# Separate on-chip buffers for the GLA half of the sample-state update in a two-layer hybrid decoder

## The diff under test

With `SAMPLE_SPLIT` on, the GLA pass (`mi` = 1) takes other buffers than the HGRN2 pass: its decay, key, query and value go to `St2` and its partial outputs to `St3` (HGRN2 keeps `St0` and `St1`), its two state buffers are `Sxre` and `Snxim` (HGRN2 keeps `xin1` and `xin2`), and its product buffer is `mix1` seen as f32 (HGRN2 keeps `xin0`). `Sxre`, `Snxim` and `St0` to `St3` are also used by the S5 sample step that follows. The arithmetic is the same.

```diff
--- before.py
+++ after.py
@@ -29,6 +29,7 @@
 ENG_M4 = 'dve'
 HILO = True
 RMS1 = True
+SAMPLE_SPLIT = True
 ENG_BD = 'dve'
 ENG_S1 = 'pool'
 ENG_S2 = 'pool'
@@ -1379,6 +1380,16 @@
             for mi, (K, st_in, st_out, G, mixcols) in enumerate((
                     (64, st_hg, hgs, a.GA, slice(0, 384)),
                     (32, st_gl, gls, a.GB, slice(384, 768)))):
+                if mi == 1 and SAMPLE_SPLIT:
+                    bh = V(SB.t[2].t[0:96, :].rearrange("p (a b) -> p a b", a=8), SB.t[2])
+                    obh = SB.t[3][0:96, 0:64]
+                    obh2 = SB.t[3][0:96, 64:128]
+                    flat = "p a b -> p (a b)"
+                    s0bufs = [V(SB.xre.t[:, :, :].rearrange(flat), SB.xre), V(SB.nxim.t[:, :, :].rearrange(flat), SB.nxim)]
+                    S1v = fview(mixb[1])
+                else:
+                    s0bufs = [xin[1][:, :], xin[2][:, :]]
+                    S1v = xin[0][:, :]
                 for j in range(3):
                     cx.dma("gq", bh[:, j, 0:K], V(scr_s[mi][j].t.rearrange("b (h k) -> (b h) k", h=6), scr_s[mi][j]))
                 cx.dma("gq", bh[:, 3, :], V(scr_s[mi][3].t.rearrange("b (h v) -> (b h) v", h=6), scr_s[mi][3]))
@@ -1388,17 +1399,18 @@
                 for half in range(4):
                     ks = slice(half * KH, (half + 1) * KH)
                     a_, kk_, q_, v_ = bh[:, 0, ks], bh[:, 1, ks], bh[:, 2, ks], bh[:, 3, :]
-                    S0a = (xin[1], xin[2])[half % 2]
-                    cx.dma("sync", S0a[0:96, 0:KV], st_in[l, :, half * KV:(half + 1) * KV])
-                    cx.tt("dve", S0a[0:96, 0:KV].re(s3, k=KH), S0a[0:96, 0:KV].re(s3, k=KH), a_.bl(64), ALU.mult)
-                    cx.tt("dve", S1a[0:96, 0:KV].re(s3, k=KH), kk_.bl(64), v_.bm(KH), ALU.mult)
-                    cx.tt("dve", S0a[0:96, 0:KV], S0a[0:96, 0:KV], S1a[0:96, 0:KV], ALU.add)
-                    cx.dma("gq", st_out[l, :, half * KV:(half + 1) * KV], S0a[0:96, 0:KV])
-                    cx.tt("dve", S1a[0:96, 0:KV].re(s3, k=KH), S0a[0:96, 0:KV].re(s3, k=KH), q_.bl(64), ALU.mult)
+                    S0 = s0bufs[half % 2][0:96, 0:KV]
+                    S1 = S1v[0:96, 0:KV]
+                    cx.dma("sync", S0, st_in[l, :, half * KV:(half + 1) * KV])
+                    cx.tt("dve", S0.re(s3, k=KH), S0.re(s3, k=KH), a_.bl(64), ALU.mult)
+                    cx.tt("dve", S1.re(s3, k=KH), kk_.bl(64), v_.bm(KH), ALU.mult)
+                    cx.tt("dve", S0, S0, S1, ALU.add)
+                    cx.dma("gq", st_out[l, :, half * KV:(half + 1) * KV], S0)
+                    cx.tt("dve", S1.re(s3, k=KH), S0.re(s3, k=KH), q_.bl(64), ALU.mult)
                     if half == 0:
-                        cx.red(obh, S1a[0:96, 0:KV].re("p (k v) -> p v k", k=KH))
+                        cx.red(obh, S1.re("p (k v) -> p v k", k=KH))
                     else:
-                        cx.red(obh2, S1a[0:96, 0:KV].re("p (k v) -> p v k", k=KH))
+                        cx.red(obh2, S1.re("p (k v) -> p v k", k=KH))
                         cx.tt("dve", obh, obh, obh2, ALU.add)
                 cx.tt("dve", bh[:, 4, :], obh, obh, ALU.mult)
                 cx.red(bh[:, 5, 0:1], bh[:, 4, :])
```

## The program it belongs to

```python
DEPTH = 2; DEC_BATCH = 128; DEC_SEQ = 1     # 16 sample sequences on each of 8 cores
A_HEADS = B_HEADS = 6; A_DK = 64; B_DK = 32; A_DV = B_DV = 64
# one token: S_t = diag(a_t) S_{t-1} + k_t v_t^T ;  o_t = S_t^T q_t
...
    o_a, s_hg_new = gated_recurrence(q_a, k_a, i_a, log_f, s_hg)      # HGRN2: S is 64 x 64 per head
    o_a = head_rmsnorm(o_a, hg_norm_g).reshape(bsz, t, A_WIDTH) * jax.nn.silu(za)
...
    o_b, s_gla_new = gated_recurrence(q_b, k_b, v_b, log_g, s_gla)    # GLA: S is 32 x 64 per head
    o_b = head_rmsnorm(o_b, gla_norm_g).reshape(bsz, t, B_WIDTH) * jax.nn.silu(zb)
...
    y_c, s_re_new, s_im_new = s5_ssm(uc, ...)                         # S5 group, its own state
    mix = jnp.concatenate([o_a, o_b, o_c], axis=-1).astype(x.dtype)
    return x + jnp.einsum('bte,ed->btd', mix, w_out), s_hg_new, s_gla_new, s_re_new, s_im_new
```

## Where the time went without the edit

| | before |
|---|---|
| median of 2 runs | 1999.16 us (1998.49 to 1999.84) |
| the profiled execution, its own time | 1999.84 us |
| its span on the slowest core (core 7) | 1998.7 us |
| spans of the other cores | 1895.8 to 1994.1 us |
| mean granted TensorE clock by core | 0.834 to 0.853 |
| busy on core 7 | PE 1493.7 us (75%), DVE 1380.6 (69%), ACT 846.3 (42%), POOL 403.2 (20%) |
| chain that ended last, by engine | PE 51%, DVE 18%, DMA 11%, issue 10%, ACT 4%, SPq 4% |

### Profiler output for the unedited kernel

How to read it: one execution, slowest core, us unless ns; L and a number is a source line. 1 busy time by engine, 2 the same in 40 slices (tenths; PEclk the granted TensorE clock), 3 DMA queues, 4 the chain that set the end, 5 groups by cost and what they waited for, 6 DMA issues and landing times.

```text
span 1998.7 us, 39801 instructions; the slowest of 8 cores (1895.8 to 1998.7 us)
## 1 busy us (share of the span) xinstructions
PE 1493.7 (75%) x13108; PEld 979.5 (49%) x13108; DVE 1380.6 (69%) x3154; ACT 846.3 (42%) x1828; POOL 403.2 (20%) x722
## 2 busy tenths in 40 slices
PE   1475199999989999995257206999899999889981
PEld 1253066556555655563135204665555555555550
DVE  0265549889888888884055732788888888888862
ACT  0183044555555454543145101545545454555530
POOL 1001112222222222230000200222222222222300
PEclk6688599889998898997688657989989888989885
DMA  9601200000100010019720230000000000001001
GB/s 153 97 15 47 83 4 23 22 23 22 44 23 22 22 39 27 23 43 140 38 51 21 63 46 15 3 22 23 34 32 23 22 22 22 23 27 39 1 12 24
DMA packets 41137, 71.83 MB, mean 36 GB/s; under 512 B 21028, under 2 KB 24008, under 8 KB 40936
## 3 DMA queue, kind: packets, MB, share of 16 engines
q1 hardware_dynamic: 33384, 46.11, 9.0%
q0 software_dynamic: 7552, 23.19, 7.9%
HBM read 64.10 MB, written 22.55 MB: 43 GB/s over the span
## 4 chain that ended last, share of the span: by engine, by line
PE 51%; DVE 18%; DMA 11%; issue 10%; ACT 4%; SPq 4%; DVEq 0%; another core or an unknown queue 0%; POOL 0%; ACTq 0%; POOLq 0%
PE pA L457 22%; PE Gp L1472 12%; PE Sp L457 5%; SPq L258 4%; PE Gp L457 4%; PE Hp L457 4%; DVE xin L495 3%; DVE Stb L495 2%; DMA GA<-cf 2%; DMA St<-scr_s 2%; DMA imp<-Sxl 2%; DVE GS L495 2%; DMA rep<-Sxl 1%; DMA scr_o<-St 1%; PE pA L464 1%
## 5 line engine op out<-in xcount | busy, mean ns | idle before, releaser
L1472 PE MATMUL Gp<-cb_sb 128*128 128x256 bf16 x3109 | 465.2, 303 | 3.2 <-issue 3.1
L457 PE MATMUL pA<-win,hT 128*128 128x384 bf16 (+2 forms) x2176 | 383.2, 321 | 8.8 <-ACT hT L485 3.5
L1472 PEld LDWEIGHTS Gp<-cb_sb 128*128 128x128 bf16 x3109 | 318.8, 108 | 79.0 <-issue 13.3
L457 PEld LDWEIGHTS pA<-win,hT 128*128 128x128 bf16 (+1 forms) x2176 | 197.4, 97 | 130.3 <-issue 17.0
L485 ACT ACT_TABLE_LOAD x100 | 128.3, 1283 | 117.4 <-PE Sp L457 76.0
L457 PE MATMUL Sp<-cb_sb,Swre 128*128 128x128 bf16 x288 | 43.1, 245 | 169.2 <-DVE Swre L526 129.2
L464 PE MATMUL Sp<-cf_sb,St 128*128 128x128 f32 (+1 forms) x64 | 8.9, 270 | 171.6 <-DMA St<-st_re 146.4
L495 POOL TENSOR_TENSOR Swim<-Stb 128x512 bf16<-128x512 bf16 x64 | 73.8, 1153 | 314.1 <-DVE Gsmall L511 111.7
L485 ACT ACTIVATE THA<-pA 128x384 f32<-128x384 f32 (+3 forms) x204 | 89.9, 441 | 106.1 <-PE pA L457 51.3
L457 PE MATMUL pA<-wout,mixT 128*128 128x512 bf16 (+1 forms) x544 | 129.6, 379 | 0.1
L495 POOL TENSOR_TENSOR Stb<-Fim,Szcim 128x512 bf16<-128x512 bf16 x64 | 78.1, 1220 | 219.4 <-DVE Szcim L495 219.4
(11 more groups left out here) (275 smaller groups left out, 3392.5 us busy)
## 6 DMA issues: line engine op xcount, KB each, us to landing
win<-w_in POOLq DMA_DIRECT2D x16, 804.0 KB, 19.2
xin<-xp SPq DMA_DIRECT2D x16, 512.0 KB, 3.8
y<-xin SPq DMA_DIRECT2D x16, 512.0 KB, 2.6
xin<-y SPq DMA_DIRECT2D x16, 512.0 KB, 3.2
yp<-xin SPq DMA_DIRECT2D x16, 512.0 KB, 3.1
wout<-w_out POOLq DMA_DIRECT2D x16, 256.0 KB, 29.9
xin<-st_hg SPq DMA_DIRECT2D x8, 384.0 KB, 3.7
hgs<-xin POOLq DMA_DIRECT2D x8, 384.0 KB, 3.2
```

The source lines that it names most:

```text
L457: self.op("pe", lambda: self.nc.tensor.matmul(out.ap, lhsT=lhsT.ap, rhs=rhs.ap, start=start, stop=stop), [lhsT, rhs], [out], cost=c, func= ...
L1472: nc.tensor.matmul(fdst[k % 2], lhsT=fid, rhs=frhs, start=True, stop=True)
```

## On the chip

Change in run time: -2.9%.

| | before | after |
|---|---|---|
| median | 1997.48 us (12 executions) | 1938.5 us (13 executions) |
| ratio | | 0.9707, 95% interval 0.9667 to 0.9747 |
| span of the slowest core, profiled | 1998.7 us (core 7) | 1930.0 us (core 3) |
| mean span of the eight cores, profiled | 1963.8 us | 1910.6 us |

The change saves 58 us (1 - 0.9707, of about 1998 us) where I forecast 24.

The account below looks back on a forecast made before the run. Kernel bound by TensorE and VectorE in the prompt tiles, but the change acts in the two sample layers, where VectorE ends the wait; 1999 - 25 + 2 = 1976 us, predicted 1975 us, range 1950 to 1996.

Parts of the forecast that it names:

- 12 us saved in layer 0 and 13 us in layer 1: Gap between HGRN2 and GLA passes, sample layers: small loads run under HGRN2, GLA follows at once; 25 us saved in all.
- the 15.65 us of GLA work: Sample layers: GLA's VectorE work, 15.65 us, can follow the HGRN2 pass at once when its loads run under that pass.
- takes back perhaps 1 us per layer: S5 sample step, both layers: now waits for GLA's last store out of `Snxim`, costing perhaps 1 us per layer.
- a 28.11 us store: Layer 1, just behind the update: shows congested DMA queues; new transfer order can shorten or lengthen this, most of the range.
- the tiles themselves keep their work: Prompt tiles: they keep their work; tile 0's earlier input load brings nothing more.
- The strongest way to the other side: First tiles' input loads, starting mid-update, collide with state loads; another 28 us stall gives about 2004 us.

## Afterwards

### Why the prediction was wrong

The forecast was 1975 us (its sum gave 1976), a gain of 24, with a range down to 1950; measured were 1938.5 us and a ratio of 0.9707, a gain of 58. The direction and the place were right, the size was not.

**The main cause is the one forecast: the second pass of the state update no longer waits for the buffers of the first.** In the profiled executions the update of the sample layer shrank from 60.8 to 44.8 us in layer 0 and from 63.8 to 45.4 us in layer 1, averaged over the cores, 34.4 of the 53.2 us by which the mean span fell. The other thing that moved is the place of four small stores, which the kernel's list scheduler put some 180 us earlier. With the new buffers and these stores put back late, the kernel still took 0.9824 of the time before, 35 us less (26 to 44 by the interval). With the buffers in layer 0 alone, and the stores late, the ratio was 0.9865; with the buffers in layer 1 alone, and the stores early, 0.9806. So both layers pay.

**The step "12 us saved in layer 0 and 13 us in layer 1" was mis-sized.** It counted only the gap between the passes, in which VectorE waited for four small loads, and counted it whole. The updates shrank by 16.0 and 18.4 us. A kernel with only the small buffers (decay, key, query, value, outputs) had updates of 52.8 and 53.0 us: that is the gap, 8 and 11 us, smaller than its length because some of VectorE's work in it stayed. The state and product buffers, alone, moved the update of layer 0 by 0.9 us, but on top of the small ones they took off another 8 us per layer.

Where these microseconds come from can be read from VectorE's order on the two slowest cores in layer 0, whose updates differ by 15.8 us. Of these, 10.0 are idle time (60.60 us with 48.01 busy before, 44.80 with 42.25 after): 7.2 us in four waits in the gap, and 2.8 us of short pauses. In a single chain each operation starts about 0.10 us after the end of the one whose result it needs. With separate state buffers the two passes are independent chains; an operation of one stands in the pause of the other, and starts 0.07 us before the end of the one ahead (at 190.01 us, where that one ends at 190.08). These overlaps take another 1.4 us off the busy time. The last 4.4 us are 19 small operations of other stages, such as the first ones of the S5 sample step, which write `Snxim` and now run in the tail (11.71 us busy there, 8.09 before). Only 1.2 us of them stood within the passes; the others filled part of the gap. In the kernel with only the small buffers the pauses still add up to 4.3 us (1.9 after), 2.3 us of such operations stand within the passes, and VectorE waits 1.9 us for HGRN2's output to come back from scratch. The forecast took the 15.65 us of GLA work as something to append to the first pass, not to interleave with it.

**The step "takes back perhaps 1 us per layer" had the wrong sign.** The forecast let the S5 sample step wait for GLA's last store. The rest of the sample layer became shorter instead, in layer 0 from 34.6 to 30.1 us. Before, the S5 sample step could not load its state until the passes had released `St0` and `St1`: on core 7 its first load was issued at 240.62 us, behind the update's last operation at 240.29. After, those two are free when the HGRN2 pass ends, and on core 3 the first load was issued at 214.54 us, 5 us ahead of the update's last operation. The chain now runs through the output's trip to scratch (3.83 and 1.99 us) and then directly into the S5 arithmetic.

**The tail of layer 1 was in the range, not in the sum.** It fell from a mean of 52.7 to 31.9 us, on the slowest cores from 74.3 to 32.4. The sum put it at nothing; the range named a 28.11 us store and called the DMA queues congested, but did not ask what congested them. It was four stores of the previous layer's S5 state, 1 KB each in pieces of 4 bytes, which the kernel's own list scheduler had left until this tail. Moving only these in the kernel before brought the tail from 52.7 to 33.1 us; putting them back in the changed one brought it from 31.9 to 49.7. On the slowest core of before it was not, or not only, that core's own stores: the 28.11 us store had landed at 1198.93 us, the core's first small store was issued at 1199.92, and from 1188 to 1198 us its DMA engines moved nothing. Since moving the stores on all cores removed every such stall (the longest such transfer that the profiles show on the 32 cores of the four kernels with early stores took 4.0 us), those of the other cores are the likely cause; no run moved the stores on some cores alone. The diff doesn't touch them; the scheduler ranks by estimated start and length of path, and the new buffers change both, though which comparison tipped was not traced. The kernel with only the small buffers already had them early, the one with only the state and product buffers did not.

**And yet that shorter tail is not the reason for most of the gain.** Moved alone, the stores changed the kernel by a ratio of 0.9979 (0.9941 to 1.0017), 4 us for a tail that was 20 us shorter. In the same profile the preparation ahead of the update of layer 1 was 10.6 us longer (113.7 against 103.1) and the last stage 5.6 us (759.8 against 754.2). Over the three kernels with early stores that are compared here (the change, its layer 1 half, the stores moved alone) against the four with late ones the mean tail of layer 1 is 18 us shorter (32.3 against 50.6), the preparation ahead of the update 5 us longer (111.4 against 106.7), where the stores now run, and the last stage 9 us longer (758.9 against 750.2). This last stage ends with the same kind of stores for layer 1, and there VectorE does wait for them: all of them leave from one buffer, `Sxl`, and the second half of the final state is not written to it before the first half has landed (on core 3 of the changed kernel VectorE waited 37.6 us for that). In the part behind the last input projection the chain holds 26.0 us of `rep` and `imp` stores on average before and 34.6 us after. Why they took longer is not shown; the last section has what points to the other cores. So the forecast's "the tiles themselves keep their work" was right for the work and wrong for the time.

**The strongest way to the other side** was that the first tiles' input loads would collide with the state loads and cost 28 us. The loads do start inside the update (at 1118.6 us on core 3), and the update is 45.3 to 45.5 us on all eight cores.

**What stays open.** With the buffers new, the early stores seem worth 23 us on the slowest core (0.9824 against 0.9707), with the old ones 4 us; by the mean over the cores it is 10 and 5 us. Only three executions stand behind the kernel with new buffers and late stores, and this doesn't settle whether the two effects add. Nor does 39 us for the updates and the tail of layer 0, with 4 or 5 for the stores, reach 58. The long tile stages differ by tens of microseconds between executions and cores, and no run isolates the rest.

### What to carry to other kernels

When one buffer serves two independent passes, count more than the gap between them: look at how full the bound engine is within each pass, since two chains on separate buffers also fill each other's pauses, and here only both kinds of buffer together did (45 us for the update, against 53 and 60 to 64 with one kind). In a kernel that orders its own instructions, compare the order of every queue after a change of buffers: transfers that the diff doesn't mention can move by far (here from 1199.9 to 1017.3 us). And a shorter stall in the middle is worth what is left of it at the end of the slowest core: here 20 us saved in one stage came out as 4 in the whole, with longer stages ahead of it and behind it.

### What the runs showed of the hardware

Stores in pieces of 4 bytes are slow, and it seems slower when more cores make them at once. In the changed kernel, core 7 ended 63 us ahead of the slowest and made its last stores with only core 6 as far along; each store moves 1 KB, and its chain has

```profile
1815.82 8.26 DMA rep<-Sxl
1824.84 9.25 DMA imp<-Sxl
```

while on core 3, one of six cores that end within 10 us of each other, the same kind of stores took

```profile
1854.53 29.62 DMA imp<-Sxl
1884.22 12.84 DMA imp<-Sxl
```

and on core 7 of before, when it was the slowest,

```profile
1935.06 16.92 DMA imp<-Sxl
1952.06 15.20 DMA imp<-Sxl
```

That the cores disturb each other is read from this pattern (over the cores of the changed kernel the chain holds 18 and 22 us of such stores for the two that end early, 29 to 51 us for the six others). The other transfers of the same core don't explain it: from 1862 to 1880 us, in the middle of the 29.62 us, core 3's DMA engines moved nothing,

```profile
DMA packets 0, 0.00 MB, mean 0 GB/s; under 512 B 0, under 2 KB 0, under 8 KB 0
```

just as those of core 7 before, from 1188 to 1198 us, near the end of its 28.11 us store. No run staggered the cores on purpose.

In the changed kernel, the window from 1015 to 1050 us on core 3, with four of these stores and one of GLA state, moved almost nothing in very many packets:

```profile
q1 hardware_dynamic: 1296, 0.05, 2.1%
```

The Trainium skill, "DMA: Bandwidth & Descriptors", section "Specifications", says that a transfer below 512 bytes is done as a read-modify-write, and its section "Rules for kernel authors" that a strided last dimension becomes one descriptor per element. The packet count agrees with the second: four stores of 256 elements would be 1,024 of the 1,296 packets. No run here shows the first by itself.
